# Taking the first 128-token block of an encoder kernel ahead of the second through branches, output projection and first query

**Profile.** One profiled execution on the slowest core, in us unless ns is written; L12 is line 12 of the kernel. 1 busy time (PEld: TensorE's weight loads), 2 busy tenths in 40 slices (PEclk: granted clock), 3 DMA queues, 4 the chain that ended last, 5 costly groups with the idle time before them and its releaser, 6 DMA issues.

```text
span 3432.6 us, 27814 instructions
## 1 busy us (share of the span) xinstructions
PE 2336.2 (68%) x9232; PEld 988.4 (29%) x9232; DVE 2001.6 (58%) x4670; ACT 561.7 (16%) x995; POOL 1969.6 (57%) x2076
## 2 busy tenths in 40 slices
PE   8998766777767766888767766888876554333334
PEld 6445432232223332243224332324222111000000
DVE  1117966654477766754457767775446888455440
ACT  1422101320011012341011011334101010000000
POOL 1002556665566556766556656666556667777775
PEclk9998887888888887999878888989898667666556
DMA  7446999999999999999999999999999999999998
GB/s 244 147 158 224 350 383 404 406 407 403 404 406 400 385 371 405 408 404 404 404 406 403 399 366 405 407 403 397 405 403 408 403 404 397 407 408 406 406 408 322
DMA packets 448751, 1294.07 MB, mean 377 GB/s; under 512 B 82064, under 2 KB 96408, under 8 KB 448480
## 3 DMA queue, kind: packets, MB, share of 16 engines
q0 software_dynamic: 295712, 1077.31, 79.4%
q1 hardware_dynamic: 152896, 214.99, 17.7%
HBM read 1274.03 MB, written 21.26 MB: 377 GB/s over the span
## 4 chain that ended last, share of the span: by engine, by line
DMA 48%; PE 21%; POOL 15%; issue 8%; DVE 7%; ACT 1%; SPq 1%; POOLq 0%; ACTq 0%; DVEq 0%
DMA v_rows<-in_peer_v,index_turned 23%; DMA u_rows<-in_peer_u,index_all 14%; POOL u_rows L874 7%; POOL v_rows L889 7%; PE sums L1236 7%; DVE u_rows L1761 3%; PE sums L944 3%; DMA idx_dram<-index_all 3%; DMA w_ring<-in_w_in 2%; PE front L985 2%; DMA wts_dram<-expert_wts 2%; DMA v_dram<-v_stage 2%; PE sums L925 2%; PE front L1061 1%; PE sums L967 1%
## 5 line engine op out<-in xcount | busy, mean ns | idle before, releaser
L1761 DVE CUSTOM_DVE_ANT_0 u_rows<-h_held,u_rows 128x1024 f32<-128x1024 f32 x1024 | 1249.2, 1221 | 854.0 <-DMA u_rows<-in_peer_u,index_all 851.5
L889 POOL DMA_INDIRECT v_rows<-in_peer_v,index_turned x1000 | 951.8, 952 | 786.8 <-PE sums L1236 529.6
L874 POOL DMA_INDIRECT u_rows<-in_peer_u,index_all x1024 | 984.9, 962 | 622.5 <-DVE index_all L1671 264.8
L1236 PE MATMUL sums<-v_rows,expert_wts_spread 128*32 128x512 f32 x4000 | 711.0, 847 | 880.1 <-DMA v_rows<-in_peer_v,index_turned 875.1
L1236 PEld LDWEIGHTS sums<-v_rows,expert_wts_spread 128*32 128x32 f32 x4000 | 130.9, 136 | 1326.2 <-DMA v_rows<-in_peer_v,index_turned 938.7
L944 PE MATMUL front<-w_ring,hT 128*128 128x512 f32 x576 | 274.7, 624 | 19.2 <-DMA w_ring<-in_w_in 19.2
L985 PE MATMUL front<-w_ring,h2T 128*128 128x512 f32 x512 | 246.9, 627 | 0.0
L1251 ACT ACT_TABLE_LOAD x91 | 116.8, 1283 | 602.0 <-DVE shifted L1653 256.6
L925 PE MATMUL front<-hT,w_ring 128*128 128x256 f32 x768 | 197.9, 410 | 24.7 <-DMA w_ring<-in_w_in 24.7
L925 PEld LDWEIGHTS front<-hT,w_ring 128*128 128x128 f32 x768 | 154.6, 207 | 87.5 <-issue 65.9
L944 PEld LDWEIGHTS front<-w_ring,hT 128*128 128x128 f32 x576 | 110.5, 200 | 183.7 <-issue 162.0
(11 more groups left out here) (148 smaller groups left out, 2216.8 us busy)
## 6 DMA issues: line engine op xcount, KB each, us to landing
w_ring<-in_w_in SPq DMA_DIRECT2D x80, 1024.0 KB, 12.2
w_ring<-in_peer_w_query SPq DMA_DIRECT2D x32, 1024.0 KB, 15.9
w_ring<-in_w_out SPq DMA_DIRECT2D x16, 1024.0 KB, 11.7
u_rows<-in_peer_u,index_all POOLq DMA_INDIRECT x1024, 11.8
v_rows<-in_peer_v,index_turned POOLq DMA_INDIRECT x1000
ca_bias<-bias_dram SPq DMA_DIRECT2D x32, 320.0 KB, 6.6
w_ring<-in_w_sb_proj SPq DMA_DIRECT2D x8, 1024.0 KB, 11.7
w_ring<-in_w_ca_proj SPq DMA_DIRECT2D x8, 1024.0 KB, 12.4
```

The lines of the kernel that those rows point to most:

```text
L874: pool.indirect_dma_start(u_rows[:, n % RU, :], None, expert_u[0], bass.IndirectOffsetOnAxis(idx[:, chunk, n % GE:n % GE + 1], 0)).then_in ...
L889: pool.indirect_dma_start(rows[:, slot, :], None, expert_v[0], bass.IndirectOffsetOnAxis(idx4[:, chunk, j, at:at + 1], 0)).then_inc(landed ...
L1236: mm = nc.tensor.matmul(sums[j * GE:(j + 1) * GE, a, :], wx[:, chunk % 2, at, j, :], rows[:, v_place(m)[1], a * HALF:(a + 1) * HALF], star ...
L1761: nc.vector.tensor_tensor_reduce(row, held_row, row, 1.0, 0.0, ALU.mult, ALU.add, dots[:, c % 2, n % GE:n % GE + 1]).then_inc(dot_set, 1)
```

**Starting point.**

| | before |
|---|---|
| time, median of 3 runs | 3428.01 us (3426.55 to 3432.68) |
| time of the profiled execution | 3434.32 us |
| its span | 3432.6 us |
| PE busy, share of the span | 2336.2 us, 68% |
| DVE busy | 2001.6 us, 58% |
| POOL busy | 1969.6 us, 57% |
| moved by DMA | 1294.07 MB, mean 377 GB/s |
| first gather issued | 300.2 us |

**Computes.**

```python
h = rmsnorm(x, norm_mix)
q_sb, k_sb, v_sb, q_ca, k_ca, v_ca, gate_sb, gate_ca = split_in_proj(h @ w_in)
o_sb = stick_breaking_attention(q_sb, k_sb, v_sb)
o_ca = chunked_rel_attention(q_ca, k_ca, v_ca, rel_table)
merged = sigmoid(gate_sb) * (o_sb @ w_sb_proj) + sigmoid(gate_ca) * (o_ca @ w_ca_proj)
x = x + merged @ w_out
h2 = rmsnorm(x, norm_ffn)
# product-key retrieval, for every block of 128 tokens
q = (h2 @ w_query).reshape(128, 8, 2, 128)
scores = einsum('thpc,hpnc->thpn', q, sub_keys)         # 2 x 128 keys a head
top_v, top_i = top_k(scores, 16)
cand = top_v[:, :, 0, :, None] + top_v[:, :, 1, None, :]
best_v, best_pos = top_k(cand, 16)                      # expert_idx from top_i at best_pos
g = softmax(best_v)
a = gelu(einsum('thkd,td->thk', expert_u[expert_idx], h2))
y = rmsnorm(x + einsum('thk,thkd->td', g * a, expert_v[expert_idx]), norm_final)
```

**Patch.** Only the first group's way from its branches to its first query is changed. Block 0 takes its branches, both output units, norm and transposes first (`lead`, 23 ticks), with block 1's branch units between them; then the first 18 ticks of the search, which hold block 0's first query and its scores, run with block 1's last branch unit and its output units beside them (`rest`). The four halves of `w_out` and the first two halves of `w_query` get buffers of their own in the gathers' bytes (`lead_w_out`, `lead_w_query`), loaded together with block 0's `x` near the start of the chunk stage; the first two halves of `w_query` are also loaded into the ring, for block 1. The first gather waits for block 1's last output unit as well as for its indices. The next group's projection, which ran beside all 170 ticks of the first search, runs beside the last 152. The groups after the first are as they were.

```diff
+LEAD_UNITS = [(7, 0), (9, 0), (11, 0), (13, 0), (7, 1), (14, 0), (15, 0), (9, 1), (11, 1), (13, 1), (14, 1), (15, 1)]
+LEAD_UNIT_AT = {(7, 0): 0, (9, 0): 2, (11, 0): 4, (13, 0): 6, (7, 1): 8, (14, 0): 10, (15, 0): 14, (9, 1): 18}
+LEAD_TICKS = 23
+REST_UNIT_AT = {(13, 1): 0, (14, 1): 5, (15, 1): 9}
+REST_TICKS = 18
+LEAD_CHAIN = 19
...
+def unit_list(gi):
+
+    if gi == 0:
+        return [(i, u) for i in order(0) if by_stage_of_blocks(i) for u in range(units_of(0, i))] + LEAD_UNITS
+    return [(i, u) for i in order(gi) for u in range(units_of(gi, i))]
+
+
+def by_stage_of_blocks(i):
+
+    return i < GATE or (i < WO and not is_branch(i))
...
-    project, more, stick, chunk, gates, merge_in, add, search = stages
+    project, more, stick, chunk, gates, lead, rest, merge_in, add, search = stages
     yield from project(0)
     extra = more(0)
     yield from islice(extra, MORE_FIRST)
@@ -369,10 +398,13 @@
     extra = gates(0)
     yield from islice(extra, GATES_FIRST)
     yield from beside(chunk(0), ca_ticks(0), extra, stage_end(0, "gates") + 2 - GATES_FIRST)
-    for gi in range(NG):
-        if gi:
-            yield from stick(gi)
-            yield from chunk(gi)
+    yield from lead()
+    listed = search(0)
+    yield from beside(islice(listed, REST_TICKS), REST_TICKS, rest(), REST_TICKS)
+    yield from beside(listed, q_ticks(0) - REST_TICKS, project(1), p_ticks(1))
+    for gi in range(1, NG):
+        yield from stick(gi)
+        yield from chunk(gi)
...
+        lead_wo = at(rows_at, 0, "lead_w_out", [P, 4, HC, HALF])
+        lead_wq = at(rows_at, 48, "lead_w_query", [P, 2, HC, HALF])
...
+        lead_h2T = at(wx_at, 0, "lead_h2T", [P, NC, P])
...
+        def mT_of(gi):
+            return hT if gi == 0 else mT
+
+        def x1_of(gi, i):
+
+            return y[:, :] if gi == 0 and i == 0 else x1[:, i, :]
+
+        def merged_turned_at(gi, a, u):
+            return front[:, (2 * (1 - u) + a if gi == 0 else 2 + merge_index(gi, a, u) % 2), :]
...
+                    if t == GATES_FIRST:
+                        sp.wait_ge(window_out, 16 * WINDOWS)
+                        for n in range(4):
+                            i, e = WO + n // 2, n % 2
+                            sp.dma_start(lead_wo[:, n, :, :], wo_cols[:, HC * e:HC * (e + 1), (i - WO) * HALF:(i - WO + 1) * HALF]).then_inc(lead_wo_in[n], 16)
+                        wait_stored(0, 1)
+                        for e in range(2):
+                            sp.dma_start(lead_wq[:, e, :, :], wq_cols[:, HC * e:HC * (e + 1), 0:HALF]).then_inc(lead_wq_in[e], 16)
+                        sp.dma_start(x1_of(0, 0), x_rows[0]).then_inc(x1_in[0], 16)
+                    yield
+
+            def store_x1(i):
+                sp.wait_ge(dve_taken, taken_count(0, PIECES - 1, i))
+                sp.dma_start(x1_dram[i], x1_of(0, i)).then_inc(x1_stored[i], 16)
+
+            def lead():
+                for t in range(LEAD_TICKS):
+                    if t == LEAD_CHAIN:
+                        store_x1(0)
+                    yield
+
+            def rest():
+                for t in range(REST_TICKS):
+                    load_halves(0, "rest", t)
+                    if t == 2:
+                        sp.wait_ge(unit_full, unit_count(0, WO - 1, 1))
+                        sp.dma_start(x1_of(0, 1), x_rows[1]).then_inc(x1_in[1], 16)
+                        load_x(1)
+                    if t == REST_UNIT_AT[PIECES - 1, 1] + 5:
+                        store_x1(1)
...
+                if n == 0:
+                    pool.wait_ge(unit_full, unit_count(0, PIECES - 1, 1))
...
+            def lead_out_tick(i, u, t):
+
+                e, part = t // 2, t % 2
+                n = 2 * (i - WO) + e
+                if t == 0:
+                    begin_unit(0, i, u)
+                    if i == WO:
+                        pe.wait_ge(mT_set, 2 * u + 2)
+                if u == 0 and part == 0:
+                    pe.wait_ge(lead_wo_in[n], 16)
+                for c in (2 * part, 2 * part + 1):
+                    mm = nc.tensor.matmul(acc_of(0, i, u), mT_of(0)[:, HC * e + c, u * P:(u + 1) * P], lead_wo[:, n, c, :],
+                                          start=(e == 0 and c == 0), stop=(e == 1 and c == HC - 1))
+                if t == 3:
+                    mm.then_inc(unit_full, 1)
...
+                if gi == 0 and m == 0:
+                    if quarter == 0:
+                        pe.wait_ge(lead_h2T_set, 1)
+                    if quarter % 2 == 0:
+                        pe.wait_ge(lead_wq_in[e], 16)
+                    for c in (2 * quarter, 2 * quarter + 1):
+                        mm = nc.tensor.matmul(front[:, 2, :], lead_h2T[:, c, :], lead_wq[:, e, c % HC, :], start=(c == 0), stop=(c == NC - 1))
+                    if quarter == 3:
+                        mm.then_inc(q_full, 1)
+                    return
                 slot = RING[gi, PIECES + g, e][0]
-                if i == 0 and quarter % 2 == 0:
+                if (i == 0 or gi == 0 and m == 1) and quarter % 2 == 0:
                     half_in(gi, PIECES + g, e)
                 if quarter == 0:
-                    if g == 0:
+                    if g == 0 or gi == 0 and g == 1:
...
+            def lead_turn_h2():
+                pe.wait_ge(h2_set, 1)
+                pe.wait_ge(mT_set, 2)
+                for c in range(NC):
+                    mm = nc.tensor.transpose(h2_turned_at(0)[:, c // 4, c % 4 * P:(c % 4 + 1) * P], h2[:, 0, c * P:(c + 1) * P], ident[:, :])
+                mm.then_inc(lead_turned, 1)
...
+            def lead():
+                for t in range(LEAD_TICKS):
+                    for i, u in LEAD_UNITS[:8]:
+                        part = t - LEAD_UNIT_AT[i, u]
+                        if is_branch(i) and 0 <= part < 2:
+                            branch_tick(0, i, 2 * u + part)
+                        if i >= WO and 0 <= part < 4:
+                            lead_out_tick(i, u, part)
+                    if t in (20, 22):
+                        branch_tick(0, 11, 2 + (t - 20) // 2)
+                    if t == 5:
+                        turn_merged(0, 0, 0)
+                    if t == 9:
+                        turn_merged(0, 1, 0)
+                    if t == 21:
+                        lead_turn_h2()
+                    yield
+
+            def rest():
+                for t in range(REST_TICKS):
+                    part = t - REST_UNIT_AT[13, 1]
+                    if 0 <= part < 2:
+                        branch_tick(0, 13, 2 + part)
+                    if t == 1:
+                        turn_merged(0, 0, 1)
+                    if t == 3:
+                        turn_merged(0, 1, 1)
+                    for i in range(WO, PIECES):
+                        part = t - REST_UNIT_AT[i, 1]
+                        if 0 <= part < 4:
+                            lead_out_tick(i, 1, part)
+                    if t == 13:
+                        pe.wait_ge(s_taken, 1)
+                        turn_h2(0, 0)
+                    if t == 16:
+                        turn_h2(0, 1)
+                    yield
...
+            def lead():
+                for t in range(LEAD_TICKS):
+                    if t == 0:
+                        table(SQRT_SET)
+                    if t == 6:
+                        take_mT(0, 0, 0)
+                    if t == 10:
+                        take_mT(0, 1, 0)
+                    if t == LEAD_CHAIN:
+                        norm_x1(0, 0)
+                    if t == 22:
+                        act.wait_ge(lead_turned, 1)
+                        nc.scalar.activation(lead_h2T[:, :, :], h2_turned_at(0).rearrange("p a (c t) -> p (a c) t", t=P), ACT.Copy).then_inc(lead_h2T_set, 1)
+                    yield
+
+            def rest():
+                for t in range(REST_TICKS):
+                    if t == 2:
+                        take_mT(0, 0, 1)
+                    if t == 4:
+                        take_mT(0, 1, 1)
+                    if t == 14:
+                        take_h2T(0, 0)
+                        norm_x1(0, 1)
+                    if t == 17:
+                        take_h2T(0, 1)
+                    yield
...
+            def lead():
+                for t in range(LEAD_TICKS):
+                    for i, u in LEAD_UNITS[:5]:
+                        if t == LEAD_UNIT_AT[i, u] + 2:
+                            take_branch(0, i, u)
+                    for i in range(WO, PIECES):
+                        if t == LEAD_UNIT_AT[i, 0] + 4:
+                            add_x(0, i, 0)
+                    if t == 20:
+                        set_h2(0, 0)
+                    if t == 21:
+                        take_branch(0, 9, 1)
+                    yield
+
+            def rest():
+                for t in range(REST_TICKS):
+                    if t == 0:
+                        take_branch(0, 11, 1)
+                    if t == 2:
+                        take_branch(0, 13, 1)
```

(58 more changed lines are left out.)

1 line of the change is left out of this document (removed).

**Forecast.** The prediction took the gathers to bound the kernel, with DMA at about 400 GB/s from soon after the first one. A 5 us gain less 4 us for the burst gave -1 us on 3428: 3427 us, range 3416 to 3437 us.

**After the run.** New time over old: 1.0015, so close to no change.

| | before | after |
|---|---|---|
| time, median of 20 runs each | 3429.56 us (3425.4 to 3433.15) | 3434.52 us (3431.34 to 3442.25) |
| ratio | | 1.0015, interval 1.0009 to 1.0021 |
| span of the profiled execution | 3432.6 us | 3436.8 us |
| first gather issued | 300.2 us | 296.1 us |
| moved by DMA | 1294.07 MB | 1296.17 MB |

The kernel is 5.0 us slower, and yet its first gather is 4.1 us earlier. So the head of the kernel became shorter, and some 9 us were lost behind it.

A forecast was written before the change was run, and what follows sets the result against it.

The forecast's parts named there:

- the kernel is bound by the gathers' bytes behind the first gather: From the first gather at 300.2 us, DMA soon moves about 400 GB/s to the end; the change leaves the gathers' bytes alone.
- a head start reaches the end: From first gather to end: what moves the first gather was counted in the kernel's time, -5 + 4 = -1 us.
- the change is worth only what it moves the first gather: Front of the kernel: with the gathers' bytes unchanged, only the shift of the first gather counts, about 5 us against 4 us.
- a few us of TensorE work: Next group's projection: starts later, so a few us of PE work move behind the first gather, mostly charged nothing.
- The size of the head's gain without the burst: Ahead of the first gather: indices near 294 us instead of 299.2, a gain of about 5 us.
- its end was put near 277 us: Block 1's last output unit: about 10 us of query and transposes now run ahead of it, so it ends near 277 us.
- From there to the indices 17 us were forecast: After block 1's last output unit: some 12 us of search, 1.5 us norm, about 3 us projection; indices near 294 us.
- The size of the burst: Chunk stage, near 131 us: early loads take 16 us at 400 GB/s, holding up the bias load's reader by some 4 us.
- the forecast of the first gather: At the first gather: 5 us gained in the head less 4 us for the burst, a sum of -1 us.

**Why the prediction was wrong.**

The kernel became 5.0 us slower (ratio 1.0015, 1.0009 to 1.0021) where the prediction had it 1 us faster and called that no change. Two causes stand outright; the second is the one that the prediction had wrong in kind:

- The seven early loads, issued in one burst into SyncE's queue, hold up the first gather by 7 to 8 us. With them alone added to the kernel before, the first gather came 6.8 us later and the time was 7.4 us longer; with them spread out in the kernel after, the first gather came 8.3 us earlier and the time was 5.5 us shorter, which is the kernel before's within the uncertainty (0.9997, 0.9988 to 1.0006).
- What block 0's earlier start gains (12.4 us at the first gather, with the early loads spread out) is lost again behind the first gather, since the next group's projection starts later against it and the loads that feed it go out late. From the first gather to the end the kernel before takes 3129 to 3131 us by its two traces; the kernel after takes 3138 to 3141 us by both its traces, with its loads spread 3141 us. So the 12.4 us are down to about 1 us at the end. In the first 50 us behind the first gather DMA moved 370 GB/s before and 333 GB/s after, and later on it is saturated and can't make up for it.

Point by point:

- That the kernel is bound by the gathers' bytes behind the first gather, and that a head start reaches the end: right for a start of the whole front. With half the matmuls of the first group's branches left out, every later instruction the same, a first gather 14 to 16 us earlier gave 14.0 us at the end. The extra 2.1 MB of the change are moved before the first gather, where DMA has room, and cost no time as bytes; even 6.3 MB more there cost nothing beyond the wait for the bias.
- That the change is worth only what it moves the first gather: **this is the step that failed.** The first gather moved by 4.1 us the right way and the end by 5.0 us the wrong way. The prediction saw the next group's projection pushed from all 170 ticks (steps of the fixed program order) of the first search into the last 152, took it for a few us of TensorE work and charged nothing for most of it, without giving a reason.
- What the push costs instead is DMA time. In the kernel after the projection waits 11.2 us for VectorE behind the first gather, and SyncE then 19.5 us for its matmuls to free a weight buffer, so that the next load of `w_in` goes out at 330.6 us, where the kernel before issued two from 309.9 us on. Over the first 100 us behind the first gather DMA moves 35.0 to 35.6 MB in all five traces without the push and 33.8 to 34.1 MB in the five with the change's new order; 1.4 MB at 404 GB/s are 3.5 us, by estimate. The bytes from the first gather to the end are the same (1243.7 and 1243.8 MB), so they are moved later, where DMA is full. TensorE's waits for weights and keys from 300 to 640 us, 24.1 and 16.8 us in two traces before, are 40.2 and 37.8 us after. With the projection pushed alone they were 39.5 us, and the time was 1.3 us longer (ratio 1.0007, 0.9998 to 1.0016); but that kernel also moved some 2 MB of `w_query` ahead of the first gather, worth 5 us by the same estimate. With them the push accounts for 7 to 9 of the 9 us by medians, for about 4 of 7 us within the traced executions. By this estimate it is the larger part; whether it is the whole the runs don't settle.
- A second place where lead turns into waiting is SyncE, which the prediction left out. It issues every load in order and stands still while a search unit's indices go to DRAM, until the read-back can be issued. Near 540 us the kernel after wrote them 6.7 us earlier than the kernel before, but right behind a weight load and a store in the queue, and read them back 2.9 us later; the next group's keys, behind it, kept TensorE waiting for 6.6 us. All four traces with the projection pushed have this, with 22.7 to 23.3 us from the one issue to the other; the four without it have 12.4 to 16.6 us and a wait of 1.0 us at most. With the read-back deferred (by 8 ticks, and for the last unit of a group by 6 ticks into the next stage, which is the one near 540 us) that wait is gone, both kernels are 11 to 15 us faster, and the difference between them shrinks from 5.0 to 1.4 us. Of the 9 us between first gather and end 5.5 us remain even so by medians, but 0.6 of 7 us within the traced executions, beside waits for the projection's weights of 25.9 against 10.0 us. So what SyncE's standing takes of the penalty lies between 3 and 7 us, by estimate. It overlaps with the push's share, as the long step comes with the push in all four traces.
- The size of the head's gain without the burst was put at 5 us. It was 12.4 us (287.8 against 300.2 us). The larger part of the error lies ahead of block 1's last output unit: its end was put near 277 us and its add came at 271.6 us in the kernel with spread loads. From there to the indices 17 us were forecast and 15.2 us passed.
- The size of the burst was put at 4 us. It was 7 to 8 us: SyncE itself was held while it issued (the two `w_query` loads took 6.6 us to issue), so that the bias load went out 5 us late and then waited behind the burst, and its reader ran at 155.3 us where it had run at 146.1 us. The errors of the two terms, 7 us and 4 us, partly cancelled, and the forecast of the first gather (4.1 us earlier against 1 us forecast) looked better than its terms were. That was luck.

The Trainium skill's page DMA: Bandwidth & Descriptors, section Queues, rings and completion order, says that each DMA engine consumes the descriptors of a ring in ring order; by that rule the descriptors of a small load are taken up behind those issued ahead of it on the same queue, and the trace agrees (bias loads behind the burst, 12.9 us of waits where the kernel before had none before 200 us). The same page, section Two DMAs through the same engine are not ordered, asks the issuing engine to wait on the first DMA's semaphore before it issues one that reads its bytes. SyncE's wait for the written indices is this one, and by that rule it can't be dropped; the kernel before with the read-back deferred shows that it can be made later, at a gain of 11 us.

What stays open: behind 1010 us both kernels run the same instructions in the same order, and the kernel after still loses about 3.8 us there by the average of two traces each (1.0 us ahead at the first index of the next group, 2.8 us behind at the last gather). With the read-back deferred the last gathers were 3398.8 us before and 3397.0 us after, against 1005.9 and 1005.0 us at the ninth index, so that no such loss shows there (the lead grew from 0.9 to 1.8 us); this fits waits in SyncE's queue that fall differently by chance or by phase, but no run singles one out.

**What to carry to other kernels.**

Before a reordering that brings the first unit of a long pipeline forward, ask what is pushed behind it, and price that work by its loads: by the room that DMA has before it is saturated and that they no longer fill, not by the busy time of the engine that computes it. A prefetch issued in one burst delays every small load behind it on the same queue: spread it, or issue the urgent one first. And an engine that issues all loads in order should not stand in a DRAM round trip: issue the dependent read some ticks later.

**What the runs showed that was not expected.**

- A small write that is to be read back took 13.5 us from its issue to the read-back's in a saturated stretch of the kernel before (16.6 us in its second trace), and 23.2 us in both traces of the kernel after, with a 1 MB load and a store just ahead of it.
- From the first gather on DMA is not at once saturated: in the kernel before it moved 370 GB/s in the first 50 us and 333 GB/s in the next 50, and about 404 GB/s only later. Loads that fall into this stretch fill room that is otherwise lost.
- SyncE's issue of a transfer is not always short: 0.33 us as a rule, but 6.60 us for the two loads that came as numbers five and six of the burst, and 5.33 us for the small write of the indices at 541.8 us, behind a load and a store.
- Reading the indices back 8 ticks later, meant as a test, made the kernel before 11 us faster (0.9966, 0.9954 to 0.9978), more than the change under study moved either way.
